# An RWKV core on one Trainium2 core: inverse products across both sets of 64 partitions, with a new order of some steps

## The diff under test

Five things, in the core alone:
1. The array a_t is turned in two halves that change places (`half_turn`), so A and the right-hand sides stand with their token halves crossed. z now goes from each 64 partitions to the other 64, X of an xy likewise, Y straight; `pe_xy` alternates X and Y head by head. The mask and the partitions of `dve_first`, u, carry and rhs follow.
2. `pe_rhs` of the old unit goes directly behind its xy of level 3; `act_rhs` follows it.
3. y goes into the tp bank instead of the second acc bank. It waits there for the columns of unit u+2; the pairs wait for y_done only before j = 1.
4. VectorE: `dve_first` and `dve_xy` are each cut in two, x(u-1,3) goes ahead of `first_y`, the carry ahead of y(u,1), and the long pieces that stood ahead of level 1 go behind it.
5. ScalarE: the first of a turn's two weight splits goes behind the second u copy and the identities.

```diff
...
-    put("upper", np.stack([strict, full, strict, full], 1).astype(np.float32))
+    turned = np.roll(strict, HALF, 1)
+    put("upper", np.stack([turned, full, turned, full], 1).astype(np.float32))
...
-    return [(m, slice(c * HALF, (c + 1) * HALF)) for m in range(4) for c in range(2)]
+def crossed(self):
+    first, second = slice(0, HALF), slice(HALF, P)
+    return (first, second), (second, first)
...
+    def half_turn(j, at, there):
+        return T.e.transpose(self.stream_banks(s)[2 + j][:, there], self.pair_rows(7, t, g, j)[at, :], ident[at, at])
     for j in range(2):
-        bank = self.stream_banks(s)[2 + j]
-        for n, slot in enumerate((7, 4, 2, 5)):
-            mm = T.e.transpose(bank[:, n * P:(n + 1) * P], self.pair_rows(slot, t, g, j), ident)
-        mm.then_inc(*T.one(self.turned))
+        half_turn(j, *self.crossed()[j]).then_inc(*T.one(self.half_turned))
+    for j in range(2):
+        for n, slot in enumerate((4, 2, 5), 1):
+            T.e.transpose(self.stream_banks(s)[2 + j][:, n * P:(n + 1) * P], self.pair_rows(slot, t, g, j), ident)
+        T.e.wait_ge(self.half_turned, 2 * u + j + 1)
+        half_turn(j, *self.crossed()[1 - j]).then_inc(*T.one(self.turned))
...
-        T.e.wait_ge(self.y_done, u - 1)
         T.e.wait_ge(self.state_done, min(u - 1, self.GROUPS))
     for j in range(2):
+        if i and j:
+            T.e.wait_ge(self.y_done, u - 1)
         for a in range(2):
             for e in range(2):
...
-        for c in range(2):
+        for at, there in self.crossed():
             for e in range(2):
-                part, at = slice(e * HD, (e + 1) * HD), slice(c * HALF, (c + 1) * HALF)
-                mm = T.e.matmul(acc[at, s, e * 512 + j * HALF:e * 512 + (j + 1) * HALF], fm[part, j, 0, at], fm[part, j, 2, at],
+                part = slice(e * HD, (e + 1) * HD)
+                mm = T.e.matmul(acc[at, s, e * 512 + j * HALF:e * 512 + (j + 1) * HALF], fm[part, j, 0, there], fm[part, j, 2, at],
...
-    for m, at in self.halves():
-        mm = T.e.matmul(gp[at, s, m * HALF:(m + 1) * HALF], self.mt[s][at, m, 0, at], self.x_inv[s][at, m, :], start=True, stop=True)
+    for m in range(4):
+        for at, there in self.crossed():
+            mm = T.e.matmul(gp[there, s, m * HALF:(m + 1) * HALF], self.mt[s][at, m, 0, there], self.x_inv[s][at, m, :], start=True, stop=True)
     mm.then_inc(*T.one(self.z[s]))
...
-    if n < LEVELS - 1:
-        for m, at in self.halves():
-            mm = T.e.matmul(acc[at, s, 512 + m * HALF:512 + (m + 1) * HALF], self.y_inv[s][at, m, :], self.z_buf[s][at, m, :], start=True, stop=True)
-        mm.then_inc(*T.one(self.x[s]))
-    for m, at in self.halves():
-        mm = T.e.matmul(acc[at, s, m * HALF:(m + 1) * HALF], self.z_buf[s][at, m, :], self.y_inv[s][at, m, :], start=True, stop=True)
+    for m in range(4):
+        at_m = slice(m * HALF, (m + 1) * HALF)
+        if n < LEVELS - 1:
+            for at, there in self.crossed():
+                mm = T.e.matmul(acc[at, s, 512:1024][:, at_m], self.y_inv[s][there, m, :], self.z_buf[s][there, m, :], start=True, stop=True)
+            if m == 3:
+                mm.then_inc(*T.one(self.x[s]))
+        for at, there in self.crossed():
+            mm = T.e.matmul(acc[there, s, 0:512][:, at_m], self.z_buf[s][there, m, :], self.y_inv[s][there, m, :], start=True, stop=True)
     mm.then_inc(*T.one(self.inv_y[s]))
...
-        mm = T.e.matmul(acc[0:HALF, s, m * HD:(m + 1) * HD], self.y_inv[s][0:HALF, m, :], self.rhs_buf[s][0:HALF, m, :], start=True, stop=True)
+        mm = T.e.matmul(acc[0:HALF, s, m * HD:(m + 1) * HD], self.y_inv[s][HALF:P, m, :], self.rhs_buf[s][HALF:P, m, :], start=True, stop=True)
...
-        mm = T.e.matmul(acc[HALF:P, s, 512 + m * HD:512 + (m + 1) * HD], self.mt[s][0:HALF, m, 0, HALF:P], self.u_buf[s][0:HALF, m, :], start=True, stop=True)
+        mm = T.e.matmul(acc[0:HALF, s, 512 + m * HD:512 + (m + 1) * HD], self.mt[s][0:HALF, m, 0, 0:HALF], self.u_buf[s][0:HALF, m, :], start=True, stop=True)
...
-        mm = T.e.matmul(acc[HALF:P, s, m * HD:(m + 1) * HD], self.y_inv[s][HALF:P, m, :], self.rhs_buf[s][HALF:P, m, :], start=True, stop=True)
+        mm = T.e.matmul(acc[HALF:P, s, m * HD:(m + 1) * HD], self.y_inv[s][0:HALF, m, :], self.rhs_buf[s][0:HALF, m, :], start=True, stop=True)
...
+    if u + 2 < self.UNITS:
+        T.e.wait_ge(self.cols, 2 * (u + 3))
     for j in range(2):
         if t:
-            T.e.matmul(acc[:, s, 512 + j * P:512 + (j + 1) * P], self.fm[i % 2][s][:, j, 1, :], self.s_buf[:, 2 * g + j, :], start=True, stop=True)
+            T.e.matmul(tp[:, s, j * P:(j + 1) * P], self.fm[i % 2][s][:, j, 1, :], self.s_buf[:, 2 * g + j, :], start=True, stop=True)
         for m in (2 * j, 2 * j + 1):
-            dst = acc[:, s, 512 + m * HD:512 + (m + 1) * HD]
+            dst = tp[:, s, m * HD:(m + 1) * HD]
...
         self.pe_z(T, u - 1, 3)
         self.pe_a_mat(T, u)
         self.pe_xy(T, u - 1, 3)
+        self.pe_rhs(T, u - 1)
         self.pe_z(T, u, 0)
         self.pe_z(T, u - 1, 4)
         self.pe_xy(T, u, 0)
         self.pe_xy(T, u - 1, 4)
-        self.pe_rhs(T, u - 1)
         self.pe_z(T, u, 1)
...
-    A.e.activation(rows(7)[:, t, g * 256:(g + 1) * 256], acc[:, s, 512:768], ACT.Copy).then_inc(*A.one(self.y_done))
+    A.e.activation(rows(7)[:, t, g * 256:(g + 1) * 256], tp[:, s, 0:256], ACT.Copy).then_inc(*A.one(self.y_done))
...
         self.act_z(A, u - 1, 3)
+        self.act_rhs(A, u - 1)
         self.act_z(A, u, 0)
         self.act_z(A, u - 1, 4)
-        self.act_rhs(A, u - 1)
         self.act_z(A, u, 1)
         self.act_u(A, u - 1, 0)
         self.act_z(A, u, 2)
         if u + 1 < self.UNITS:
             self.act_columns(A, u + 1)
-        if u <= 3:
-            split_hi(A, self.out.first[0] + 2 * u - 1)
         self.act_u(A, u - 1, 1)
         if u + 1 < self.UNITS:
             self.act_identity(A, u + 1)
+        if u <= 3:
+            split_hi(A, self.out.first[0] + 2 * u - 1)
         self.act_y(A, u - 1)
...
     V.e.wait_ge(self.masked, 4 * u + 4)
-    for c in range(2):
-        at = slice(c * HALF, (c + 1) * HALF)
-        V.e.copy_predicated(self.y_inv[s][at], levels[at, 0, 0, :].unsqueeze(1).to_broadcast([HALF, 4, HALF]),
-                            self.mt[s][at, :, 0, at]).then_inc(*V.one(self.first_y))
-def dve_xy(self, V, u, n):
+    for at, there in self.crossed():
+        V.e.copy_predicated(self.y_inv[s][there], levels[at, 0, 0, :].unsqueeze(1).to_broadcast([HALF, 4, HALF]),
+                            self.mt[s][at, :, 0, there]).then_inc(*V.one(self.first_y))
...
         self.dve_masks(V, u)
-        self.dve_first(V, u)
+        self.dve_first_x(V, u)
         if old:
-            self.dve_xy(V, u - 1, 3)
-        self.dve_xy(V, u, 0)
+            self.dve_x(V, u - 1, 3)
+        self.dve_first_y(V, u)
         if old:
-            self.dve_xy(V, u - 1, 4)
+            self.dve_y(V, u - 1, 3)
+        self.dve_x(V, u, 0)
+        if old:
+            self.dve_y(V, u - 1, 4)
+        self.dve_y(V, u, 0)
+        self.dve_x(V, u, 1)
+        if old:
+            self.dve_carry(V, u - 1)
+        self.dve_y(V, u, 1)
         if u in (1, 2):
             self.dve_weigh(V, u - 1)
         elif u in (3, 4):
...
         elif u == half_way + 2:
             self.dve_gn_add(V, 0)
             self.dve_bonus(V, 1)
-        self.dve_xy(V, u, 1)
-        if old:
-            self.dve_carry(V, u - 1)
+        self.dve_x(V, u, 2)
+        self.dve_y(V, u, 2)
         if u == half_way:
             self.dve_bonus(V, 0)
         elif u == half_way + 2:
             self.dve_shift(V, 1)
-        self.dve_xy(V, u, 2)
         if old:
             self.dve_state(V, u - 1)
...
     last = self.UNITS - 1
-    self.dve_xy(V, last, 3)
+    self.dve_x(V, last, 3)
+    self.dve_y(V, last, 3)
     for b in range(2):
         self.dve_gate(V, 0, b)
     self.dve_gn_mean(V, 1)
     self.dve_gn_centre(V, 1)
-    self.dve_xy(V, last, 4)
...
```

More of the change, by code:

```diff
@@ L2080, in __init__ @@
                 self.rhs, self.rhs_done, self.u, self.u_done = sem(n + "rhs"), sem(n + "rhs_done"), sem(n + "u"), sem(n + "u_done")
-                self.carry, self.carry_done = sem(n + "carry"), sem(n + "carry_done")
+                self.carry, self.carry_done, self.half_turned = sem(n + "carry"), sem(n + "carry_done"), sem(n + "half_turned")
                 self.y, self.y_done, self.state, self.state_done = sem(n + "y"), sem(n + "y_done"), sem(n + "state"), sem(n + "state_done")
@@ L2571, in place @@
                 return u % 2, u // 2, u // self.GROUPS, u % self.GROUPS
-            def halves(self):
-                return [(m, slice(c * HALF, (c + 1) * HALF)) for m in range(4) for c in range(2)]
+            def crossed(self):
+                first, second = slice(0, HALF), slice(HALF, P)
+                return (first, second), (second, first)
             def stream_banks(self, s):
@@ L2877, in dve_masks, with dve_first_x @@
```

(31 more changed lines are left out.)

## The computation

```python
def wkv7(r, w, k, v, a, b):
    def step(S, inp):
        r_t, w_t, k_t, v_t, a_t, b_t = inp
        sa = jnp.einsum('bhvk,bhk->bhv', S, a_t)
        S = S * w_t[:, :, None, :] + sa[..., None] * b_t[:, :, None, :] + v_t[..., None] * k_t[:, :, None, :]
        y = jnp.einsum('bhvk,bhk->bhv', S, r_t)
        return S, y
```

## Baseline

| what | value |
|---|---|
| median of three runs | 1446.81 us |
| the profiled execution | 1445.13 us |
| its span, first to last instruction | 1443.2 us |
| TensorE, busy | 1386.0 us |
| VectorE, busy | 859.2 us |
| ScalarE, busy | 696.1 us |
| HBM traffic over the span | 152 GB/s |

### One profiled run, no edit

How to read it: one execution, slowest core, us unless ns; L and a number is a source line. 1 busy time by engine, 2 the same in 40 slices (tenths; PEclk the granted TensorE clock), 3 DMA queues, 4 the chain that set the end, 5 groups by cost and what they waited for, 6 DMA issues and landing times.

```text
span 1443.2 us, 22799 instructions
## 1 busy us (share of the span) xinstructions
PE 1386.0 (96%) x8450; PEld 1143.4 (79%) x8450; DVE 859.2 (60%) x1236; ACT 696.1 (48%) x1104; POOL 38.2 (3%) x41
## 2 busy tenths in 40 slices
PE   6999999999999999999899989999999998999998
PEld 4888877878788788888776788877888887788887
DVE  4545568866644555555966567656555667465554
ACT  5434456665465454444544333225444556454442
POOL 0000000000000000000000000110000010000000
PEclk9999999999999999999899999999999999999999
DMA  8655546555454565554543000304555651255552
GB/s 278 218 175 174 182 132 208 169 166 188 161 175 147 143 218 174 176 194 154 168 148 115 2 2 31 108 29 149 188 189 179 229 167 41 88 179 188 186 189 103
DMA packets 145515, 220.40 MB, mean 153 GB/s; under 512 B 16752, under 2 KB 65150, under 8 KB 145312
## 3 DMA queue, kind: packets, MB, share of 16 engines
q1 hardware_dynamic: 145440, 219.36, 46.3%
HBM read 218.26 MB, written 1.05 MB: 152 GB/s over the span
## 4 chain that ended last, share of the span: by engine, by line
PE 86%; DVE 7%; ACT 4%; issue 1%; DMA 1%; SPq 0%; POOL 0%; ACTq 0%; DVEq 0%
PE acc L288 12%; PE gp L288 12%; PE acc L290 11%; PE acc L289 11%; PE gp L290 11%; PE gp L289 11%; PE tp L905 1%; DMA sb_raw<-in_ffn_w 1%; PE gp L2644 1%; ACT sb_w_hi L261 1%; PE acc L2660 1%; DVE sb_w_lo L277 1%; PE acc L2657 1%; PE acc L2617 1%; ACT sb_xa_hi L452 1%
## 5 line engine op out<-in xcount | busy, mean ns | idle before, releaser
L277 DVE TENSOR_TENSOR sb_w_lo<-sb_raw,sb_w_hi 128x1024 fp32r<-128x1024 f32 (+1 forms) x380 | 452.2, 1215 | 226.1 <-ACT sb_w_hi L261 224.5
L261 ACT ACTIVATE sb_w_hi<-sb_raw 128x1024 fp32r<-128x1024 f32 (+1 forms) x380 | 388.2, 1053 | 221.2 <-PE acc L290 107.6
L288 PE MATMUL gp<-sb_w_hi,sb_xa_hi 128*128 128x512 f32 (+1 forms) x752 | 300.2, 399 | 12.9 <-DVE sb_xa_lo L459 9.9
L290 PE MATMUL gp<-sb_w_lo,sb_xa_hi 128*128 128x512 f32 (+1 forms) x752 | 292.5, 389 | 0.0
L289 PE MATMUL gp<-sb_w_hi,sb_xa_lo 128*128 128x512 f32 (+1 forms) x752 | 292.1, 388 | 0.0
L288 PEld LDWEIGHTS gp<-sb_w_hi,sb_xa_hi 128*128 128x128 f32 x752 | 142.0, 189 | 46.3 <-issue 10.1
L290 PEld LDWEIGHTS gp<-sb_w_lo,sb_xa_hi 128*128 128x128 f32 x752 | 141.8, 189 | 29.9
L289 PEld LDWEIGHTS gp<-sb_w_hi,sb_xa_lo 128*128 128x128 f32 x752 | 142.2, 189 | 27.1 <-issue 0.5
L288 PE MATMUL acc<-sb_w_hi,sb_mid_hi 128*128 128x512 f32 x408 | 159.1, 390 | 0.0
L290 PE MATMUL acc<-sb_w_lo,sb_mid_hi 128*128 128x512 f32 x408 | 158.9, 389 | 0.0
L289 PE MATMUL acc<-sb_w_hi,sb_mid_lo 128*128 128x512 f32 x408 | 158.7, 389 | 0.0
(11 more groups left out here) (406 smaller groups left out, 1772.5 us busy)
## 6 DMA issues: line engine op xcount, KB each, us to landing
sb_raw<-in_ffn_w SPq DMA_DIRECT2D x264, 256.0 KB, 4.4
sb_raw<-in_mlp_w SPq DMA_DIRECT2D x256, 256.0 KB, 2.9
sb_raw<-in_w_in SPq DMA_DIRECT2D x72, 256.0 KB, 3.2
sb_raw<-in_a_w_rkv SPq DMA_DIRECT2D x48, 256.0 KB, 4.5
sb_raw<-in_xattn_w_kv SPq DMA_DIRECT2D x32, 256.0 KB, 3.4
sb_raw<-in_w_out SPq DMA_DIRECT2D x16, 256.0 KB, 2.9
sb_raw<-in_xattn_w_q SPq DMA_DIRECT2D x16, 256.0 KB, 3.0
sb_raw<-in_xattn_w_o SPq DMA_DIRECT2D x16, 256.0 KB, 3.0
```

Source lines behind the costliest of these rows:

```text
L261: A.e.activation(w_hi[:, s, :, 0:n], raw[:, r, :, 0:n], ACT.Copy).then_inc(hi_done, 1)
L277: V.e.tensor_tensor(w_lo[:, s, :, 0:n], raw[:, r, :, 0:n], w_hi[:, s, :, 0:n].bitcast(F32), ALU.subtract).then_inc(lo_done, 1)
L288: e.matmul(dst, xh, wh, start=start, stop=False)
L290: return e.matmul(dst, xh, wl, start=False, stop=stop)
```

## Timing with the edit

Change in run time: -0.77%.

The changed kernel took 1436.23 us, the median of five runs (1431.73 to 1438.47), against 1446.47 for the kernel before in as many: ratio 0.9923, 95% interval 0.9912 to 0.9934. It is faster by some 10 us; the forecast was 1435.0, its range 1428 to 1441. The profiled execution took 1436.71 us, with a span of 1434.8.

What follows compares the result with a forecast made beforehand. The core was taken as TensorE's work strung on a chain of hand-overs. Turn savings summed to 11.8 us, net 11.6 with unit 0 and the tail: 1445.1 to about 1433.5, plus 1.7 for the median, 1435.0; range 1428 to 1441.

Steps and rivals of the forecast that it cites:

- The price of the packing: In each xy: X and Y go four quadrants at a time, 0.47 us together where X, then Y took 0.93.
- two at a time: Rival, in xy: X and Y use only two quadrants at once, xy stays 0.93 us, total about 1446.5; chance 0.09.
- turn-taking in a bank: Rival, every z and xy: row halves exclude each other in a bank, z takes 0.93 us, total about 1464; chance 0.04.
- The walk: Step-by-step start times through turn 3 from its first pair; next turn starts at 16.14 us against 18.1.
- the columns: `pe_columns`: 10 transposes for 8 with more changes of array shape, +0.65 us, range +0.2 to +1.5.
- The clock granted in full: Core: clock at 1.00, the 2.4 GHz level; a granted clock below 1.00 there was a sign of being wrong.
- On SP nothing is moved: SP's queue: unchanged, its waits on y_done 4 and 6 only come earlier; no cost counted.
- POOL's small jobs stay hidden: POOL: its two small jobs in the core stay covered by other work, no cost counted.
- the masks behind turn 5: VectorE, next to be late: free at about 17.0 us in turn 5, next masks due near 17.3.
- The 0.47 us at the last unit: Tail behind the loop: the last unit's xy saves 0.47 us.

Runs made afterwards that it cites:

- e2: Changed kernel with crossed layout, alternation and new columns, but all queues and y's bank as in the kernel before; ratio to before 1.0021.
- e3: Changed kernel with new queues and y's bank, but straight layout, full transposes and X then Y as in the kernel before; ratio to before 0.9972.
- e9: Changed kernel with SP's twelve weight chunks after the gate weights held until y of the seventh unit; ratio to the kernel before 0.9925.
- e4: Changed kernel with the half transposes replaced by one full transpose against an identity rolled by 64 columns; ratio to the kernel before 0.9926.
- e10: Changed kernel with both the rolled identity for the half transposes and SP's later weight chunks; 1428.50 us, ratio to the kernel before 0.9880.
- e11: Changed kernel with rolled identity and later weights, plus u_second and its copy ahead of the next unit's columns; 1429.88 us, ratio to before 0.9884.
- e1: Changed kernel with the alternation undone: in each xy all eight products of X, then all of Y; ratio to the kernel before 0.9959.
- e8: Changed kernel with ScalarE's first weight split back ahead of the second u copy; 1439.27 us against 1445.70 for the kernel before, one execution.
- e12: Changed kernel again, unaltered, on one chip with three other runs; 1436.48 us, ratio to the kernel before 0.9933.
- e5: Changed kernel with the right-hand sides back behind xy(u-1,4) on TensorE and ScalarE; 1442.17 us against 1445.70 for the kernel before, one execution.
- e7: Changed kernel with VectorE's long pieces back ahead of x(u,1); 1457.31 us against 1445.70 for the kernel before, one execution.

## Looking back

### Why the prediction was right, and where it was wrong

**The price of the packing: right.** I took 0.47 us for X and Y together; their first and last matmuls start 0.47 apart. Both rivals that doubted it fall by the same rows: not two at a time (0.93), and no turn-taking in a bank, since z stays at 16 loads in 0.54 us. The Trainium skill, TensorEngine Tiling (Array Packing), section Gotcha 1: PSUM Pressure, says that different row tiles can't access the same PSUM bank at once. This trace does not agree: in xy, too, both row tiles write each bank, on different partitions, and all 32 start within 0.47 us.

**The walk: right within 0.1 us at nearly every step.** From the turn's first pair: z(u,0) 4.84 (forecast 4.74), xy(u,0) 6.10 (6.00), z(u,1) 7.31 (7.23), z(u,2) 9.78 (9.72), the second column copy 12.07 (12.17), y 13.12 (13.25), next turn 15.95 (16.14). The largest term that was off is the columns, taken at +0.65: they cost +0.55 (1.57 against 1.02). Six turns came out 0.2 us shorter than forecast, so the loop without turn 7 saved 11.2 us, not 9.9. (The last step of the forecast's sum is 0.2 off: 1433.5 and 1.7 make 1435.2, not 1435.0.)

**What the packing earned, and what the order.** The walk was right as a sum, and e2 and e3 show what the prediction did not say: packing on the old queues saves nothing, because its saving goes into waits for the x copies, and its dearer columns then lengthen the wait for u. Only with the queues of e3 does a shorter product reach the end of the turn.

**The clock granted in full: wrong, in unit 0.** I gave unit 0 +0.65 for its columns and named a lower clock in the core only as a sign of being wrong. It lost 2.0 us. The timelines of TensorE in unit 0, after and then before, right behind the columns:
```profile
797.50 0.63 PE L289 MATMUL tp<-sb_w_hi,sb_xa_hi 128*128 128x512 f32 x1
...
798.91 1.81 PE L2625 MATMUL acc<-sb_arena 64*128 64x256 f32 x8
```
```profile
794.86 0.39 PE L288 MATMUL tp<-sb_w_hi,sb_xa_hi 128*128 128x512 f32 x1
...
795.64 1.14 PE L2617 MATMUL acc<-sb_arena 64*128 64x256 f32 x8
```
The same matmul takes 0.63 instead of 0.39 and the first pairs 1.81 instead of 1.14: the granted clock was at the lower level, 1.2 GHz, from 796.9 to 800.3. TensorE had stood 1.11 us ahead of the columns in both kernels; what differs is the ten transposes with their four half-wide ones. The runs tie the two together: of nine profiled executions with half transposes eight have this stretch in unit 0 (all but e9), of five with full ones (before, e3, e4, e10, e11) none. That is an association over 14 executions and no mechanism. e9 gives the columns' price without it: unit 0 at 17.39, +0.38.

**"On SP nothing is moved": wrong, in turn 7.** I looked at SP's waits and not at what its transfers lie under. Beneath the shorter turn 7 the weights run at a DMA share of 0.74 (0.70 before), and TensorE stands in the middle of `pe_carry`:
```profile
919.05 0.31 PEld L2702 LDWEIGHTS acc<-sb_gain_b,sb_arena 64*64 64x64 f32 x4
...
920.06 0.27 PE L2702 MATMUL acc<-sb_gain_b,sb_arena 64*64 64x64 f32 x2 [0.62 <-issue]
```
The DMA view (queue, kind: packets, MB, share of 16 engines) shows what else is in those queues. From 909.5 to 917.5:
```profile
q1 hardware_dynamic: 927, 2.01, 76.7%
...
sb_raw<-in_mlp_w SPq DMA_DIRECT2D x8, 256.0 KB, 6.5
sb_raw<-in_a_wo SPq DMA_DIRECT2D x4, 256.0 KB, 4.7
```
and from 917.6 to 918.2, in the same view:
```profile
q8 instruction: 1, 0.02, 10.0%
```
The 16 KB of instructions come only at 917.87, 10.0 us after the load before, and TensorE goes on 2.19 us later. In all ten executions that have such an idle time (after, e1 to e8, e12; 0.60 to 1.53 us) TensorE goes on between 2.2 and 2.5 us after such a load began. What it stops at is one place in its queue and not one product: counted from the start of the trace, 12,210 of TensorE's records (weight loads, matmuls and the steps of its sequencer) stand ahead of the stop in each of the ten, though it falls into `pe_carry` in eight and into a z in e3 and e4. In the four without (before, e9 to e11) TensorE reaches that place 2.6 to 4.3 us after the load began and runs on. In the kernel before, for one, the DMA view has the load between 926.0 and 926.6, and the place is a weight load at 928.78, within the z that the timeline shows from 928.43:
```profile
q8 instruction: 1, 0.02, 10.1%
```
```profile
928.43 0.68 PE L2644 MATMUL gp<-sb_shadow,sb_shade 64*64 64x64 f32 x15
```
So code that comes too late for its place fits all fourteen (that queue 8 carries TensorE's code is inferred from this fit). Both sides of it moved. With the same TensorE queue the load began 8.3 and 8.5 us into turn 7 beneath the weights (after, e12) and 5.5 without them (e9), 10.3 with them and 8.3 without in e4 and e10. And the kernel before, whose load began 8.95 us into its turn 7 beneath the same weights, reached the place only after 11.7 us; the changed kernel is there after 9.8. That the traffic causes the stall is shown by e9 to e11, which take it away; that it does so by holding up this load is what the records fit, and no run moved the load alone.

**"POOL's small jobs stay hidden": half wrong, and cheap.** With turns of 15.95 us turn 6 is too short for the group norm's power on POOL. VectorE's queue after:
```profile
909.83 1.23 DVE L3103 TENSOR_TENSOR sb_arena<-sb_arena,sb_stat 128x1024 f32<-128x1024 f32 x1 [1.85 <-POOL sb_stat L3139]
910.97 1.28 DVE L2891 TENSOR_TENSOR sb_shade<-acc,sb_consts 128x512 f32<-128x512 f32 x2
```
The masks of unit 7 start 1.42 us into the turn instead of 1.16 as in turn 3. The shorter turns of e4 and e10 show the price: TensorE idles 0.63 us ahead of `pe_a_mat`. I had named the masks behind turn 5 as the next to be late; turns 5 and 6 took their 15.95 like the others.

**The rest.** The start (794.87 for 793.23) has lower-clock stretches of 3.4 us at 206 and 500 us, ahead of anything the change touches; of the other executions some have both, e3 with the old columns among them, some one or neither, as e10, whose unit 0 starts at 792.85. They belong to the spread of the runs. The 0.47 us at the last unit came: from z(7,3) to z(7,4) the changed kernel takes 5.45 us (924.53 to 929.98), the kernel before 5.90; the tail as a whole varies by more.

### What to carry to other kernels

Faster products pay only where the queues let them reach the end of the loop, so move the waits first and read each engine's queue for what stands behind a wait. After a loop gets shorter, look again at everything that was timed to it, weight traffic, the engine's own instruction loads and a helper engine's jobs above all, because they now lie under other work. A layout that needs the two halves of the partitions exchanged can have it from the transpose itself, by a rolled identity, at no cost in instructions: with it and the later weights this change is worth 18 us (1428.50 against 1446.67) instead of 10.

### What had not been expected of the hardware

- Four half-wide transposes among full ones cost more than their size: TensorE's loads stop 0.17 us at two of the changes of shape (where its queue also waits for its own earlier half transposes; no run parts the two), and in unit 0 the clock then fell to its lower level for 3.4 us in eight of nine executions.
- TensorE can stand 0.6 to 1.5 us in the middle of a product, waiting for no engine, in a turn under which weights arrive (199 GB/s in e2's turn 7, 256 in the changed kernel's); the trace calls it issue, it stood at one and the same place of TensorE's queue each time, until 2.2 to 2.5 us after a 16 KB instruction load began, and it went when the weights came later.
- Of the six executions with 1.3 us or more of such idle time in turn 7 (e1 to e5, e7) five show the lower clock within 2.1 us of its end, for 10.2 to 20.5 us; e3 does not. The four with 0.6 to 0.9 us show none.
